# A hybrid streaming encoder on eight cores: new instruction orders, a finer first load, and one block over three stages instead of two

## What was changed

1. `input_stage` returns its five engine parts as the other stages do. `run_parts` puts input, key and attention parts in one block. The barrier behind the input stage is gone, and waits stand in its place.
2. The first piece of the input is loaded in two halves around tile u0, `x_hi` and `x_lo` are counted per channel block, and only the products with tile u0 wait for them. All ten doublings stand behind the rest of tile u2.
3. DVE's gate loop calls `turn_outputs` behind gs1 and gb0, and twice after the loop. ACT takes each gb gate after the two w1 copies that follow it in PE's order.
4. In the odd stage, `end_out(0)` goes ahead of `begin_out(3)`; ACT rounds oo7 ahead of `round_mix(1)`; DVE does `apply_gates(3)` between the rests of oo4 and oo5.

The moves into functions of their own and the new indentation are left out here.

```diff
+def run_parts(nc, parts):           # was run_both(nc, keys_part, attention_part)
+    with nc.Block() as block:
+        @block.sync
+        def _(sp):
+            for part in parts:
+                part[0](sp)
...                                  # the same for gpsimd, tensor, scalar, vector
-        input_stage(nc, m, a, area)
+        input_part = input_stage(nc, m, a, area)
...
-        run_both(nc, keys_part, attention_part)
+        run_parts(nc, (input_part, keys_part, attention_part))
# input_stage, SP
-            piece(0)
+        half = KH // 2
+        sp.dma_start(xr[0][:, 0:half], a["x_cols"][0][:, 0:half]).then_inc(x_loaded[0], 16)
         send_tiles(m, sp, 1)
+        sp.dma_start(xr[0][:, half:KH], a["x_cols"][0][:, half:KH]).then_inc(x_half_loaded, 16)
         piece(1)
...
-            sp.wait_ge(x_lo_done, NPIECE // 2)
+        sp.wait_ge(x_lo_done, KH * NPIECE // 2)
# input_stage, POOL
-            pool.memset(m.w3, 0.0)
+        pool.memset(m.w3, 0.0).then_inc(m.w3_cleared, 1)
+        pool.wait_ge(ca_ready, 1)
# input_stage, ACT
-            def x_high(i):
+        def x_high(i, ks=None):
...
-                for k in range(KH):
+            for k in ks or range(KH):
+                if i == 0 and k == KH // 2:
+                    act.wait_ge(x_half_loaded, 16)
...                                  # then_inc(x_hi_done, 1) at each k, not at the last
-            x_high(0)
+        x_high(0, range(KH // 2))
         round_tile(m, act, 0)
+        x_high(0, range(KH // 2, KH))
...
-            act_order = [key for key in order if key != ("gb", 3)]
-            act_order.insert(act_order.index(("w1", 7)) + 1, ("gb", 3))
+        act_order = [key for key in order if key[0] != "gb"]
+        for i in range(4):
+            act_order.insert(act_order.index(("w1", 2 * i + 1)) + 1, ("gb", i))
# input_stage, PE
                 def x_ready(k):
-                        if k % KH == 0:
-                            pe.wait_ge(x_lo_done, 2 * c + k // KH + 1)
+                    if t == 0:
+                        pe.wait_ge(x_lo_done, KD * c + k + 1)
# input_stage, DVE
-            def x_low(i):
+        def x_low(i, ks=None):
...
-                dve.wait_ge(x_hi_done, i + 1)
-                for k in range(KH):
+            for k in ks or range(KH):
+                dve.wait_ge(x_hi_done, KH * i + k + 1)
...                                  # then_inc(x_lo_done, 1) at each k, not at the last
-            cur, nxt = double(4, pow_a, pow_b)
-            x_low(0)
+        x_low(0, range(KH // 2))
         rest_tile(m, dve, TILE["u0"])
+        x_low(0, range(KH // 2, KH))
         x_low(1)
...
         rest_tile(m, dve, TILE["u2"])
-            cur, nxt = double(LOG_SCALE - 4, cur, nxt)
+        cur, nxt = double(LOG_SCALE, pow_a, pow_b)
...
-                if i == 3:
+            if i == 1:
+                turn_outputs(1, 2)
+            elif i == 3:
                 scale_u(0, 0, 8 * NU)
+            elif i == 4:
+                turn_outputs(3, 2)
             elif i == 5:
                 scale_u(1, 8 * NU, G)
                 keep_inputs()
-                if i % 2:
-                    turn_outputs(i, 2)
+        turn_outputs(5, 2)
+        turn_outputs(7, 2)
         dve.nop().then_inc(ca_ready, 1)
...
-            tt(m.zt[:, :, 0:GC], m.zt[:, :, 0:GC], diag, ALU.add)
+        tt(m.zt[:, :, 0:GC], m.zt[:, :, 0:GC], diag, ALU.add).then_inc(m.zt_ready, 1)
# key_stage, SP
+        sp.wait_ge(m.zt_ready, 1)
+        sp.wait_ge(m.w3_cleared, 1)
         for j in range(TC):
# key_stage, PE, ahead of each of the first eight fills
+            if n < len(m.banks):
+                left = len(m.input_ring.by) - len(m.banks)
+                m.input_ring.wait_emptied(pe, left + (n - left) % len(m.banks))
# key_stage, DVE, ahead of the tree
+        m.input_ring.wait_emptied(dve, m.last_state)
+        dve.wait_ge(m.zt_ready, 1)
# odd_stage, PE
             begin_out(2)
+            end_out(0)
             begin_out(3)
-            for i in range(NPR):
+            for i in range(1, NPR):
                 end_out(i)
# odd_stage, ACT
             round_tile(m, act, TILE["oo6"])
+            round_tile(m, act, TILE["oo7"])
             round_mix(1)
-            round_tile(m, act, TILE["oo7"])
# odd_stage, DVE
             apply_gates(2)
+            rest_to(TILE["oo4"])
+            apply_gates(3)
             rest_to(TILE["oo5"])
-            apply_gates(3)
             mix_rest(1)
```

More of the change, by code:

```diff
@@ L426, in input_stage @@
     m.w3_moved = w3_moved
+    m.zt_ready, m.w3_cleared = m.sem("zt_ready"), m.sem("w3_cleared")
     plan = Plan()
@@ new lines, in tensor_part, with transposes, x_ready @@
+    def tensor_part(pe):
+        def transposes(fill, pairs):
+            ring.wait_free(pe, fill)
+            for dst, src in pairs:
+                last = nc.tensor.transpose(dst, src, m.ident)
+            last.then_inc(ring.filled, 1)
+        pe.wait_ge(consts, 7)
+        for key in order:
+            n = index[key]
+            if key[0] == "ms":
+                ring.wait_free(pe, n)
+                for t in range(3 * key[1], 3 * key[1] + 3):
+                    pe.wait_ge(laid, 2 * (t + 1))
+                    w, o = block_rows(t), P * (t % 3)
+                    nc.tensor.matmul(ring.bank(n)[:, o:o + w], m.ones[0:w], diagonal[t % 3][0:w, 0:w], start=True,
+                                     stop=True, skip_group_check=True)
+                    o, w8 = 3 * P + P // TC * (t % 3), w // TC
+                    last = nc.tensor.matmul(ring.bank(n)[:, o:o + w8], picked[t % 3][0:w].rearrange("p j c -> p (j c)"),
+                                            eights[0:w, 0:w8], start=True, stop=True, skip_group_check=True)
+                last.then_inc(ring.filled, 1)
+            elif key[0] == "u":
+                _, t, c = key
+                wait_tile(m, pe, TILE[f"u{t}"])
+                ring.wait_free(pe, n)
+                def x_ready(k):
+                    if t == 0:
+                        pe.wait_ge(x_lo_done, KD * c + k + 1)
+                tile_product(nc, m, ring.bank(n)[:, 0:CHUNK], TILE[f"u{t}"], m.xhi, m.xlo,
+                             slice(CHUNK * c, CHUNK * (c + 1)), x_ready).then_inc(ring.filled, 1)
+            elif key[0] in ("gs", "gb"):
+                i = TILE[f"{key[0]}{key[1]}"]
+                wait_tile(m, pe, i)
+                ring.wait_free(pe, n)
+                tile_product(nc, m, ring.bank(n)[:, 0:NQ], i, m.xhi, m.xlo, slice(Q0, Q0 + NQ)).then_inc(ring.filled, 1)
+            elif key[0] == "w1":
+                pe.wait_ge(ba_ready, 1)
+                transposes(n, [(ring.bank(n)[:, P * (2 * i + r):P * (2 * i + r) + P], m.ba[:, r, 2 * key[1] + i])
+                               for i in range(2) for r in range(2)])
+            elif key[0] == "v":
+                g2 = key[1]
+                if g2 in (0, 4 * NU):
+                    pe.wait_ge(u_scaled, 1 if g2 == 0 else 2)
+                ring.wait_emptied(pe, index["w1", g2 // 2])
+                ring.wait_free(pe, n)
+                b = ring.bank(n)
+                for e in range(2):
+                    for r in range(2):
+                        last = nc.tensor.matmul(b[NST * e:NST * e + NST, NCH * r:NCH * r + NCH],
+                                                m.w1[:, g2, r, NST * e:NST * e + NST], m.uj[:, 2 * g2 + e, :],
+                                                start=True, stop=True)
+                last.then_inc(ring.filled, 1)
+            elif key[0] == "z":
+                q = key[1]
+                pe.wait_ge(bb_kept, 1)
+                pe.wait_ge(ca_ready, 1)
+                ring.wait_free(pe, n)
+                for i in range(4):
+                    g2 = 4 * q + i
+                    for r in range(2):
+                        last = nc.tensor.matmul(ring.bank(n)[0:ODD + GC, P * i:P * i + P], bbd[r][:, g2, :],
+                                                m.ca[:, r, g2, 0:TC], start=(r == 0), stop=(r == 1))
+                last.then_inc(ring.filled, 1)
@@ L951, in key_stage @@
+    return sync_part, gpsimd_part, tensor_part, scalar_part, vector_part
 def key_stage(nc, m, a, area):
```

824 lines of the change are left out of this document (378 added, 446 removed).

## The computation

```python
# even layer
z = rmsnorm(h) @ w_in                      # 1024 -> q|k|v|g_sb (512 each), u|g_ssm (512 each)
y_sb  = stick_breaking(rmsnorm(q), rmsnorm(k), v) * silu(g_sb)      # 8 heads of 64
y     = gelu(s5_scan(u, ...))              # 32 groups of 16 channels, a complex diagonal state of 64 each
y_ssm = y * sigmoid(y @ w_glu + b_glu) * silu(g_ssm)
h     = h + concat(y_sb, y_ssm) @ w_out
# odd layer
z = rmsnorm(h) @ w_in                      # q (16 heads), k and v (2 heads), gate
o = window_attention_with_sinks(rmsnorm(q), rmsnorm(k), v)          # window 128, meta tokens
h = h + (o * silu(gate)) @ w_out
```

## The kernel as it stood

| | us |
|---|---|
| median of 3 runs | 438.13 (438.08 to 438.24) |
| the profiled execution, whole | 437.95 |
| its span, first to last instruction of the slowest core (core 0) | 436.2 |
| span of the quickest core (core 5) | 433.6 |

### Its profile

How to read it: one execution, slowest core, us unless ns; L and a number is a source line. 1 busy time by engine, 2 the same in 40 slices (tenths; PEclk the granted TensorE clock), 3 DMA queues, 4 the chain that set the end, 5 groups by cost and what they waited for, 6 DMA issues and landing times. The chain is left out here.

```text
span 436.2 us, 8029 instructions; the slowest of 8 cores (433.6 to 436.2 us)
## 1 busy us (share of the span) xinstructions
PE 391.0 (90%) x3185; PEld 359.4 (82%) x3185; DVE 303.3 (70%) x674; ACT 212.4 (49%) x411; POOL 60.5 (14%) x57
## 2 busy tenths in 40 slices
PE   0799999955979999999999999999997998989777
PEld 0799999945979999999997797566797998979566
DVE  7775697999469999434441055899956667959981
ACT  4768744443640310424422145687745567746840
POOL 1000030300330050024620100221200440000000
PEclk9999999967989999999999999799998999889999
DMA  7999479740046330013200006082300566952201
GB/s 186 329 334 323 138 208 106 202 147 2 2 46 68 95 97 2 2 48 98 98 0 2 2 0 193 1 247 76 98 2 2 151 186 203 283 192 98 96 2 48
DMA packets 16853, 48.08 MB, mean 110 GB/s; under 512 B 5504, under 2 KB 6016, under 8 KB 16672
## 3 DMA queue, kind: packets, MB, share of 16 engines
q1 hardware_dynamic: 15472, 43.24, 33.4%
q0 software_dynamic: 768, 2.16, 4.1%
q10 hardware_dynamic: 576, 2.16, 1.4%
HBM read 43.69 MB, written 2.69 MB: 106 GB/s over the span
## 5 line engine op out<-in xcount | busy, mean ns | idle before, releaser
L236 PE MATMUL wide<-x_hi,w_hi_a 128*128 128x352 f32 (+1 forms) x224 | 72.0, 322 | 13.2 <-DVE w_lo_a L222 13.2
L236 PE MATMUL wide<-x_hi,w_lo_a 128*128 128x352 f32 (+1 forms) x224 | 70.3, 314 | 0.0
L236 PE MATMUL wide<-x_lo,w_hi_a 128*128 128x352 f32 (+1 forms) x224 | 70.2, 314 | 0.0
L236 PEld LDWEIGHTS wide<-x_hi,w_hi_a 128*128 128x128 f32 x224 | 44.0, 196 | 13.6 <-issue 13.5
L222 POOL TENSOR_TENSOR w_lo_a<-w_raw,w_hi_a 128x1024 fp32r<-128x1024 f32 x13 | 32.8, 2532 | 120.3 <-ACT w_hi_a L215 120.3
L236 PEld LDWEIGHTS wide<-x_lo,w_hi_a 128*128 128x128 f32 x224 | 44.2, 197 | 0.0
L236 PEld LDWEIGHTS wide<-x_hi,w_lo_a 128*128 128x128 f32 x224 | 43.8, 196 | 0.0
L1071 PE MATMUL wide<-w_hi_a,x_hi 128*128 128x256 f32 (+1 forms) x104 | 30.2, 290 | 3.2 <-PEq L447 2.5
L215 ACT ACTIVATE w_hi_a<-w_raw 128x1024 fp32r<-128x1024 f32 x25 | 26.1, 1053 | 12.9 <-DMA w_raw<-w_even 7.1
L1071 PE MATMUL wide<-w_lo_a,x_hi 128*128 128x256 f32 (+1 forms) x104 | 30.1, 289 | 0.0
L1071 PE MATMUL wide<-w_hi_a,x_lo 128*128 128x256 f32 (+1 forms) x104 | 29.8, 287 | 0.0
(11 more groups left out here) (394 smaller groups left out, 1088.9 us busy)
## 6 DMA issues: line engine op xcount, KB each, us to landing
w_raw<-w_even SPq DMA_DIRECT2D x20, 512.0 KB, 5.2
x_ring<-w_odd SPq DMA_DIRECT2D x12, 512.0 KB, 5.2
ca<-x_rows SPq DMA_DIRECT2D x8, 512.0 KB, 10.5
w_raw<-w_odd SPq DMA_DIRECT2D x6, 512.0 KB, 5.1
x_ring<-wo_odd SPq DMA_DIRECT2D x5, 512.0 KB, 4.5
x_ring<-x_cols SPq DMA_DIRECT2D x3, 704.0 KB, 10.0
k_or_s<-x_cols SPq DMA_DIRECT2D x3, 704.0 KB, 14.2
x_ring<-w_even SPq DMA_DIRECT2D x4, 512.0 KB, 9.4
```

Of the source, the lines that this page charges most:

```text
L236: ins = nc.tensor.matmul(out, w[:, k], x[:, k, cols], start=(k == 0 and n == 0), stop=(k == KD - 1 and n == 2))
```

## Expected

TensorE, busy 391.0 us (90%), was taken as the bound, so gains lie in its waits or in late engines ahead. 437.95 - 1.3 - 3.6 - 0.3 + 2.1 - 1.75 = 433.1, plus 0.2 gives 433.3 us; range 430.5 to 436.0.

## Measured

The edit saved 1.6% of the run time.

The changed kernel took 431.29 us (median of 4 runs, 430.51 to 431.71), the kernel before 438.19 us beside it. The ratio is 0.9838, with a 95% interval of 0.9821 to 0.9855. The forecast was 433.3 with a range of 430.5 to 436.0: the direction and the range were right, and 2.0 us of the gain were not in the sum.

A forecast was written before the change was run, and what follows sets the result against it.

The forecast's parts named there:

- start: Before the first product: half a piece less loaded ahead of tile u0 brings it 1.3 us earlier.
- gate loop: Input stage: VectorE reads gb0 and gb2 ahead of turn_outputs, so the v products begin 3.6 us earlier.
- barrier, at `keep(0)`: Between input and key stage: removal gains VectorE only 0.3 us; TensorE's lead becomes a 4.6 us wait at keep(0).
- low clock behind `keep(0)`: Key stage: TensorE's longer wait at keep(0) is followed by a new stretch at low clock, costing 2.1 us.
- clock spells from the edges to the odd stage: Between the keys and the end: nothing was said to change, so no gain or loss was summed.
- end: Odd stage's last part: end_out(0) fills TensorE's 2.3 us wait and the rest comes earlier, gaining 1.75 us.
- the clock holds: Rival: TensorE waits 4.6 us before keep(0) but goes on at 2.4 GHz, giving 431.2 us; chance 0.17.
- The stated bound of 2.4: Start: upper bound of its gain in us, if all 2.5 us of doublings were what VectorE lacked.
- The attention and odd stages: Between the keys and the end: nothing changes, so all that is left at keep(0) passes through.
- The slower rival: Behind the wait at keep(0): the clock stays at 1.2 GHz on and on, 441.2 us at 20 us; chance 0.03.

The follow-up runs named there:

- e1: Changed kernel with the first input piece loaded whole again ahead of tile u0; ratio 0.9869 to the kernel before.
- e8: Kernel before with only the three stages merged into one block with explicit waits, all orders as before; ratio 1.0026 to the kernel before.
- e6: Changed kernel with the rests of k0, v2 and v3 moved from GpSimd to VectorE; 426.4 us, ratio 0.9733 to the kernel before.
- e9: Changed kernel with the rests of k0, v2 and v3 on VectorE and the barrier behind the input stage back; ratio 0.9780 to the kernel before.
- e10: Changed kernel with the rests of k0, v2, v3 on VectorE and turn_outputs(3, 2) ahead of v0's rest; 425.2 us, ratio 0.9704 to the kernel before.
- e4: Changed kernel with the input stage in its own block again, barrier behind it; ratio 0.9825 to the kernel before.

## Afterwards

### Why the prediction was right, and where its terms were off

On core 0, forecast and found, us earlier (+):

| step | forecast | found |
|---|---|---|
| start | 1.3 | 3.0 |
| gate loop | 3.6 | 3.0 |
| barrier, at `keep(0)` | 0.3 | 0.5 |
| low clock behind `keep(0)` | -2.1 | -2.2 |
| clock spells from the edges to the odd stage | 0 | 1.4 |
| end | 1.75 | 1.3 |
| sum | 4.85 | 7.0 |

The forecast was 433.3 and the time 431.29. That the rival "the clock holds" had nearly this figure (431.2) is chance: the clock did not hold. Two terms, the start and the clock spells behind the edges, were too small by 3.1 us, and two, the gate loop and the end, too large on this core by 1.05.

- **The start** is the step that failed. "I take 1.3, since a load ended ScalarE's wait" read one core of eight. On the other seven VectorE was late, and on core 0 both were late at the same moment (11.83 and 11.86), so taking work from either alone would have gained little there, and taking it from both gained from both. The stated bound of 2.4 fell short for the same reason: it took the larger of two gains where the change had both. What bound it in the end was ScalarE's rounding, 1.6 us earlier in the median: by the load (1.1, e1 to the changed kernel) and, it seems, by the two x_hi that no longer stood ahead of it (0.5, before to e1). That the doublings cost nothing in their new place held: the gap before the product behind them stayed 0.64, and 3.1 us earlier (53.94 to 50.84).
- **The gate loop** was right in mechanism and, over the cores, in size: 3.3 to 4.1 in the medians, where 3.6 was forecast. Core 0's 3.0 is one of the smaller gains. The step "the rest of v0 must wait until 90.75 for ScalarE, when its load lands" took the stall as 1.2; on core 0 it was 1.87, as the load took 5.8 us from the rest of gb2 and not 5.2, and the median of the cores was 0.7. The wait of 5.4 stood ahead of the sixth w1 fill, not the fifth, which changes nothing. The rest went as told: `ca_ready` wasn't late (VectorE's last `turn_outputs` ended at 107.25, the first z stood at 108.47), and the new wait for gb1's bank came, 3.5 where 2.7 was said.
- **The barrier** was right, and it was the step on which the sum turned: 0.3 us for VectorE, a wait of 4.3 where 4.6 was said. e8 shows it alone and e6 and e9 show its reason. The tree started 0.28 earlier than the shift of the v fill alone explains (6.30 against 6.02); the other 0.2 is that VectorE's chain was that much shorter.
- **The low clock** was right in place and size (2.2, e8 2.2). The rival "the clock holds" is out for a wait of 4.3: all eight cores of the changed kernel had a spell there. In e6, with waits of 1.3 to 1.4 us, it did hold.
- **The attention and odd stages** were taken as unchanged. TensorE's waits there are, but the clock behind them is not. Behind the wait on `rows`, first before (2.24 us of wait), then changed (2.15):

```profile
383.14:388.14 5.00, 5.00 (x29) 5.00 (x30) 3.53 (x4) 0.21 (x1) 0.00 (x0) 0.66 0.56 168
```

```profile
379.14:384.14 5.00, 5.00 (x38) 4.81 (x39) 3.54 (x4) 1.73 (x3) 0.00 (x0) 1.00 0.62 212
```

  Before, 29 matmuls in 5 us, after, 38, behind the same wait. This spell is gone. Core 0 has 13.7 us at the low clock between the edges and `weigh(2)` where it had 17.1, and 3.4 us at half the clock are 1.7, which covers the 1.4. On cores 3 and 4 that time stayed at 13.7, and TensorE's waits there became 1.3 us shorter instead. No edit stands there. But it isn't chance either: e8, the merge alone, has the same 1.5 (144.8 to 143.3). So the sum priced only the first half of what the merge does to the clock, -2.2 behind `keep(0)`, and left out the 1.4 that came back later. Why the two come together is open.
- **The end** gave 1.3 and not 1.75. `apply_gates(3)` was to find its product there; it waited 0.45, as TensorE had a spell of low clock at 409 to 412 which before was hidden under the later wait on `split_x` (on cores 2 to 4 of the kernel before it was there, with the wait 1.5 and the same 19.4 us in all):

```profile
414.91 0.68 DVE L2237 TENSOR_TENSOR mix<-mix,bank 64x512 f32<-64x512 f32 x1 [0.45 <-PE bank L1912]
```

  So `begin_out(2)` began 0.7 later than forecast against the same mark. With the wait gone, the spell counts. e6 shows the stretch without it: on seven cores with no spell there it took 17.7 us, 1.7 less than before, near the forecast's 1.75.
- **The slower rival** (a clock that stays low) did not come: the spell was over after 5 us. That the merge could be slower was right in e8 by another mechanism, the new low clock, which the sum had as a term but no rival priced alone.

### What to carry to other kernels

A barrier is worth what the engine that is late *behind* it gains, not what TensorE's idle time shows: follow that engine to the next place where TensorE waits for it, and price the clock behind the longer wait, and what comes back of it further on. Read the wait that opens a kernel on all cores, not on the slowest: two engines that are late at the same time look like one. The same holds for a releaser that the profile names: on core 0 ScalarE's wait for a load was put down to TensorE, which happened to end at that moment. When a small operation of a chain takes ten times what its neighbours take, look at what the other engine does in that time; here that paid some 4.7 us, where the barrier's removal alone cost about 1.

### What the runs showed of the hardware

- Two long GpSimd products (4.75 us in all) held a pair of VectorE's 48-element products for 4.68 us, where the next such pair took 0.38. With the rests on VectorE both pairs took 0.39. The Trainium skill ("SBUF — State Buffer", Who interferes with whom) says that a VectorE instruction with two SBUF inputs contends with a GpSimd instruction that reads SBUF and waits for all of it. By that rule the trace agrees.
- GpSimd's clearing of a buffer, which only writes, held other instructions. In e10 it ran from 105.95 for 3.65 us, and a `TENSOR_SCALAR` and a `COPY` of VectorE that met it took 3.07 and 3.00 us. In the changed kernel, where they came just ahead of it, each took 0.17, and the products of two operands beside it kept their 0.17 to 0.26. In e10 the hold used up all but 0.19 us of VectorE's wait for ScalarE behind it, so it cost nothing:

```profile
106.56 3.07 DVE L793 TENSOR_SCALAR scratch<-scratch 128x16 f32<-128x16 f32 x1
106.65 3.00 DVE L795 COPY a_powers<-a_powers 128x32 f32<-128x32 f32 x1
...
105.95 3.65 POOL L524 MEMSET x_ring<- 128x4096 f32 x1 [22.83 <-PE bank L719]
```

- The length of a wait alone doesn't tell if a low clock follows. In e4 waits of 2.0 us at `keep(0)` had one behind them on cores 0 and 5, one of 2.2 us on core 1 had none. In e6 waits of 1.3 to 1.4 us on seven cores had none, and one of 1.9 us on core 5 had one. What decides it is open; the spells' cost was 1.5 to 2.4 us each.
